# A decoder layer with dilated attention: the far sums leave PSUM through ScalarE instead of VectorE

**Trace summary.** One profiled execution on the slowest core, in us unless ns is written; L12 is line 12 of the kernel. 1 busy time (PEld: TensorE's weight loads), 2 busy tenths in 40 slices (PEclk: granted clock), 3 DMA queues, 4 the chain that ended last, 5 costly groups with the idle time before them and its releaser, 6 DMA issues.

```text
span 1434.7 us, 23137 instructions; the slowest of 8 cores (1423.7 to 1434.7 us)
## 1 busy us (share of the span) xinstructions
PE 1255.0 (87%) x6975; PEld 603.6 (42%) x7064; DVE 576.5 (40%) x1002; ACT 737.3 (51%) x1358; POOL 304.4 (21%) x320
## 2 busy tenths in 40 slices
PE   2857987888887788778999999998999999999998
PEld 1334444444443334444433333454444444444443
DVE  6425455445542244999511112264411411311420
ACT  4536555645555887667999999643301300300310
POOL 4133152151150124584411011232000000000000
PEclk9989999999998987888999999999999999999999
DMA  9972953854546954252765645589712002002001
GB/s 199 185 93 89 150 101 93 150 101 111 75 74 138 171 159 120 75 170 57 159 127 110 128 87 95 173 249 226 117 45 73 1 31 87 0 30 88 1 30 59
DMA packets 112534, 151.57 MB, mean 106 GB/s; under 512 B 40192, under 2 KB 84224, under 8 KB 111648
## 3 DMA queue, kind: packets, MB, share of 16 engines
q1 hardware_dynamic: 83136, 109.23, 32.2%
q0 software_dynamic: 29280, 40.87, 16.3%
HBM read 130.03 MB, written 45.96 MB: 123 GB/s over the span
## 4 chain that ended last, share of the span: by engine, by line
PE 69%; ACT 8%; issue 6%; DVE 6%; DMA 5%; POOL 2%; SPq 2%; another core or an unknown queue 1%; ACTq 0%; DVEq 0%; POOLq 0%
PE pp L922 15%; PE pp L932 15%; PE pp L849 8%; PE pp L884 8%; PE pp L716 4%; PE pp L702 4%; PE pp L724 3%; PE pp L903 2%; PE pp L788 2%; DMA arena<-xr 2%; ACT arena L1054 2%; ACT arena L1063 1%; ACT arena L977 1%; POOL arena L1454 1%; DMA h_d<-arena 1%
## 5 line engine op out<-in xcount | busy, mean ns | idle before, releaser
L1063 ACT ACTIVATE arena<-pp,arena 128x1024 bf16<-128x1024 f32 (+7 forms) x384 | 295.6, 919 | 31.6 <-PE pp L849 27.9
L1089 ACT ACTIVATE arena<-pp 128x512 f32<-128x512 f32 x128 | 76.4, 597 | 315.3 <-PE pp L922 313.6
L922 PE MATMUL pp<-arena 128*128 128x512 bf16 x1003 | 222.3, 381 | 1.1
L932 PE MATMUL pp<-arena 128*128 128x512 bf16 x1004 | 220.6, 379 | 1.0
L849 PE MATMUL pp<-arena 96*128 96x512 bf16 (+3 forms) x640 | 187.8, 362 | 23.3 <-ACT arena L1063 12.9
L884 PE MATMUL pp<-arena 128*65 128x512 bf16 (+3 forms) x640 | 189.4, 365 | 16.9 <-DVE arena L1309 10.8
L1454 POOL TENSOR_TENSOR arena<-arena 64x512 bf16<-64x512 f32 x64 | 99.9, 1562 | 288.6 <-DMA arena<-rd_d 282.6
L922 PEld LDWEIGHTS pp<-arena 128*128 128x128 bf16 x1024 | 100.5, 98 | 122.0 <-issue 2.2
L932 PEld LDWEIGHTS pp<-arena 128*128 128x128 bf16 x1024 | 100.0, 98 | 121.0
L1358 DVE TENSOR_TENSOR arena<-arena 128x512 bf16<-128x512 f32 x128 | 88.7, 693 | 136.5 <-ACT arena L1089 136.5
L1294 DVE TENSOR_TENSOR arena<-arena 128x128 bf16<-128x128 bf16 x128 | 39.7, 315 | 220.2 <-ACT arena L1063 220.1
(11 more groups left out here) (151 smaller groups left out, 1452.7 us busy)
## 6 DMA issues: line engine op xcount, KB each, us to landing
arena<-xr SPq DMA_DIRECT2D x48, 512.0 KB, 8.4
arena<-w_ff POOLq DMA_DIRECT2D x16, 1024.0 KB, 15.5
arena<-rd_d SPq DMA_DIRECT2D x32, 256.0 KB, 4.0
h_d<-arena SPq DMA_DIRECT2D x16, 512.0 KB, 8.5
arena<-h_d SPq DMA_DIRECT2D x16, 512.0 KB, 3.5
out<-arena SPq DMA_DIRECT2D x16, 512.0 KB, 2.6
vf_d<-arena SPq DMA_DIRECT2D x128, 32.5 KB, 5.6
va_d<-arena SPq DMA_DIRECT2D x8, 520.0 KB, 13.0
```

What stands on the lines that cost most here:

```text
L922: mm = e.matmul(ps[b], lhsT=W13[:, kk, f * 128:(f + 1) * 128], rhs=hnT4[:, c, kk, :], start=(kk == 0), stop=(kk == 7))
L932: mm = e.matmul(ps[b], lhsT=hid3[:, f, j * 128:(j + 1) * 128], rhs=w2_rows(f)[:, half * 512:(half + 1) * 512], start=(f == 0), stop=(f == 31))
L1063: e.activation(out=pf[:, i0 * 128:1024], in_=pairs[p][:, i0 * 128:1024], func=AF.Exp, scale=rkB3[:, n, h:h + 1]).then_inc(e_done, 1)
L1089: e.activation(out=rl[n % 2], in_=ps[b], func=AF.Relu).then_inc(free[b], 1)
```

**Starting point.**

| | us |
|---|---|
| median of 3 runs | 1440.76 (1439.15 to 1441.96) |
| the profiled execution's own time | 1436.25 |
| its span, slowest core | 1434.7 |
| spans of the 8 cores | 1423.7 to 1434.7 |
| PE busy in the span | 1255.0 (87%) |
| ACT busy | 737.3 (51%) |
| DVE busy | 576.5 (40%) |
| POOL busy | 304.4 (21%) |

**Reference program.**

```python
DILATED_BRANCHES = ((128, 1), (512, 4), (2048, 16))

def dilated_attention(q, k, v, rel_bias):
    # query t attends, in branch (w, d), to keys t - d*j for j = 0..w/d (causal)
    for offs, bias in branches:                       # softmax sums of the three branches are added
        idx = tq[:, None] - offs[None, :]
        logits = jnp.einsum('bqhd,bqkhd->bhqk', qi, k[:, idx]) * scale + bias
        ...
    return out

def reference(x, ...):
    xn = rms_norm(h, norm_mix_g)
    qa, ka, va, c_q, c_kv, k_rope = split(xn @ w_in)
    out_a = dilated_attention(norm(qa), norm(ka), va, rel_bias)   # 8 heads
    out_b = causal_block_attention(qb, kb, vb)                    # 8 heads, dense causal
    h = h + concat(out_a, out_b) @ w_o
    h = h + square(relu(rms_norm(h) @ w_ff1)) @ w_ff2
    return h
```

**Modification.** The step "of", the copy of a far sum from PSUM to SBUF, is put into the list two slots later, and it is ScalarE that carries it out, as an activation with the function Copy. Source, destination and the semaphores that it waits for and raises stay as they are. Each of the 16 far tiles of a core has one such copy.

```diff
             if kind == "f":
-                O.add("of", f, k, p, M)
+                O.later(2, lambda: O.add("of", f, k, p, M))
...
+                elif t[0] == "of":                       # in ScalarE's queue
+                    _, f, g, p, rt = t
+                    q.wait_ge(pv_done, g + 1)
+                    q.wait_ge(oc_done, f)
+                    dst = Ofar3[:, :, rt * 512:(rt + 1) * 512].rearrange("p h (r c) -> p h r c", c=128)[:, :, :, 16:128]
+                    src = pairs[p][0:65, :].rearrange("p (h r c) -> p h r c", h=2, r=4)[:, :, :, 16:128]
+                    e.activation(out=dst, in_=src, func=AF.Copy).then_inc(oc_done, 1)
...
-                elif k == "of":                          # in VectorE's queue
-                    _, f, g, p, rt = t
-                    q.wait_ge(pv_done, g + 1)
-                    q.wait_ge(oc_done, f)
-                    dst = Ofar3[:, :, rt * 512:(rt + 1) * 512].rearrange("p h (r c) -> p h r c", c=128)[:, :, :, 16:128]
-                    src = pairs[p][0:65, :].rearrange("p (h r c) -> p h r c", h=2, r=4)[:, :, :, 16:128]
-                    e.tensor_copy(out=dst, in_=src).then_inc(oc_done, 1)
```

**Effect.** The edit cost 0.77% of the run time.

The changed kernel takes 1451.86 us (median of 6 runs, 1447.7 to 1454.14) against 1441.36 us for the kernel before in the same comparison: a ratio of 1.0077, with a 95% interval of 1.0058 to 1.0096. It is about 11 us slower.

The account below looks back on a forecast made before the run. The prediction took VectorE to bound the dilated heads, except in the first far stage. Gains of about 1 us (first far stage), 3 each (second, third) and 1 to 2 (fourth) made 8 to 9 us: 1432.5 us, range 1424 to 1440.

Parts of the forecast that it names:

- The dilated heads are bound by VectorE: From 574 to 664 us, near and far tiles alike, VectorE was taken as the bound, busy for 87.53 of 90 us.
- Two slots on, the copy asks little more of ScalarE's queue than the next exponential would.: In the far groups, the delayed copy was said to wait for the same value matmuls that ScalarE mostly waits for, 9.5 us.
- the first far stage, from which the forecast had about 1 us: Stage from 561 to 574 us, taken as not bound by VectorE (busy 9.16 of 13 us), to give about 1 us.
- 28 us in which ScalarE is idle, and 0.7 to 1.1 us a copy.: From 574 to 664 us, ScalarE's idle 28 us were to hold the 16 copies, 11 to 17 us in all.
- The strongest way to the other side: Copy delays ScalarE's next exponential and TensorE's scores 0.5 us per far tile, GpSimd holding far stages: 1447 us; slower's chance 0.09.
- GpSimd as the next to bind: Ahead of the third far stage, GpSimd, busy 21.19 of 22 then 12.62 of 14 us, would bind next, limiting the gain.

**Why the prediction was wrong.**

The forecast was 1432.5 us, faster by 8 to 9 us; measured was a kernel slower by about 11 us.

**The main cause.** The copy was put into a closed chain that had no slack. A slot is one turn of the kernel's list, with one score group in it; a far tile has two groups, whose exponentials are a wide one (896 columns) and a narrow one (384). In a far stage each tile's values are added up by TensorE (1.39 us). ScalarE's next wide exponential (0.92 us; behind the later tiles it is one of the near tiles that follow) overwrites the probability buffer that these matmuls read, so it waits for them. The scores two groups on write the banks that this exponential empties, and the next tile's values stand behind those scores in TensorE's queue, 0.54 us later. With the hand-overs that makes some 3 us a tile, and the pace before was 2.95 us in the mean. A step due two slots on is put down at the end of the slot that follows the values, which is ahead of this exponential and behind the one before it. The copy too waits for the values, so it started when the exponential could have, and the exponential came 0.82 us later (copy at 571.65, exponential at 572.47). The pace became 3.72 us a tile, and the dilated heads took 128.1 us from first to last far value step instead of 115.4. With the copy put one slot later, behind the wide exponential, on the same engine and with the same work, the kernel took 0.9987 times the time of before (0.9972 to 1.0002), at 2.84 us a tile. With the copy one slot earlier, ahead of the narrow exponential too, it was 1.0172 times (1.0151 to 1.0192), at 4.21 us a tile.

The PSUM page of the Trainium skill (PSUM — Partial Sum Buffer, section "Engine vs sequencer instructions") says that ScalarE's queue is strictly first in, first out. The trace agrees: the exponential, whose scores were there at 570.18 and whose values were done at 571.50, started only at 572.47, as the copy ended.

**"The dilated heads are bound by VectorE", from its 87.53 busy us of 90.** Wrong as a bound that would give time back. With 13 of 14 parts of VectorE's far copies left out and nothing given to ScalarE, 13.8 us of its work, the dilated heads took 114.5 us from first to last instead of 115.4. The whole kernel took 0.9996 times the time (0.9973 to 1.0019), with 3.6 us of clearing added before the dilated heads. In the far stages the chain through TensorE and ScalarE set the pace for most tiles. VectorE held it up at a few: the far values waited 6.0 us a core for its multiplies, and 4.4 with the copies cut. Perfetto Trace Analysis in the Trainium skill (section "Identifying the Most-Contended Engine") takes the occupancy of VectorE and ScalarE as the sign of which engine to relieve first. Here it misled: VectorE was 97% occupied over the near and far stages from 574 to 664 us, and taking 13.8 us of copies from it was worth 0.9 us in the dilated heads.

**"Two slots on, the copy asks little more of ScalarE's queue than the next exponential would."** This is the step that failed. Half of it was right: the copy waits for what the next exponential waits for. ScalarE's far and near exponentials waited 27.0 us for the far values before (9.5 and 17.5 us in the two groups), and after it the copy waited 27.1 us, 19.7 for the values and 7.4 for VectorE's near sums. For the most part the wait wasn't added, it moved. What the prediction passed over is that the exponential then has to wait for the copy's 0.91 us as well. It looked at what releases the copy, and not at what stands behind it in the queue. In the first far stage, from which the forecast had about 1 us, the four value steps took 11.2 us from first start to last instead of 8.5 (means of 8 cores). And 9.5 us of ScalarE waiting for value matmuls was the sign of the chain, but was read as room: here the idle time of ScalarE ahead of its link of the chain was no room, and that behind the link was.

**"28 us in which ScalarE is idle, and 0.7 to 1.1 us a copy."** Both right, but for a slip in a sum (ScalarE's rows add up to 61.96 us busy, not 61.95): 0.912 us each, 14.6 us in all. They would have fitted, and did when put one slot later. ScalarE's throughput was not the limit.

**The strongest way to the other side.** It named the mechanism, the copy holding up the next exponential and through it the next scores, but at 0.5 us for each of 16 tiles and 1447 us. Measured: 0.77 us an interval inside the far stages (3.72 less 2.95), on 12 of 16 tiles 9.2 us. The rest of the 12.7 us, 3.5, lies in the stretches between, which hold the fourth copy of each pair. It goes with the copy's place too: from the last value step of one far stage to the first of the next it took 26.3 us before and 27.5 after, 26.3 with the copy one slot later and 28.8 with it one slot earlier (means of 8 cores).

**GpSimd as the next to bind.** Not tested: the far stages never came early enough to meet it. The 12.62 of 14 us, from 628 to 642, that the prediction puts ahead of the third far stage lie in part within it: its first values start at 634.76 us.

**Left open.** Why the stretches between the far stages did not get shorter with less work on VectorE was not separated: in the first of them, with VectorE's copies cut, TensorE, ScalarE and VectorE are all over 16 of 18 us busy. No run took near work from VectorE, so whether that would shorten them is open. In the fourth far stage the granted clock was lower after too (0.66 against 0.70 on core 0), and its share of the loss there was not separated. And the first dense half took 96.8 us before, 100.6 after, and from 97.8 to 101.1 us in the four experiments, one of which has 3.6 us of clearing in it; no cause for the spread was sought.

**What to carry to other kernels.**

Before an instruction is moved to an engine with idle time, ask what ends that idle time and what stands next in that queue: if the moved instruction and the next one wait for the same thing, the moved one's duration is added to whatever chain the next one is in. Put it behind the link and not ahead of it; here one slot made the difference between 1.0077 and 0.9987. And an engine that is busy for 97% of a stage is the bound only if taking work from it shortens the stage, which a kernel that leaves the work out can show before anything is rebuilt.

**What the runs showed of the hardware.**

- The same copy, 65x896 f32 from PSUM to SBUF, takes 0.912 us on ScalarE and 1.082 us on VectorE.
- A far value step of 16 narrow matmuls takes 1.39 us where the granted clock is 0.50, that is at 1.2 GHz, and 0.84 us where it is 1.00 (2.4 GHz). Both occur within the fourth far stage of the kernel before, so a link of the chain, and the pace with it, depends on the clock: in that stage the steps of core 0 came 2.32, 2.43 and 2.65 us apart, against 3.09, 3.02 and 2.64 in the first, which ran at 0.50 throughout; the last interval of each, at 0.50 in both, is alike.
